# A decoder layer on eight cores: the mixer's tiles in reversed order, convolution work between the key products

**Profiler page.** How to read it: one execution, slowest core, us unless ns; L and a number is a source line. 1 busy time by engine, 2 the same in 40 slices (tenths; PEclk the granted TensorE clock), 3 DMA queues, 4 the chain that set the end, 5 groups by cost and what they waited for, 6 DMA issues and landing times. The chain is left out here.

```text
span 1089.3 us, 12586 instructions; the slowest of 8 cores (1073.7 to 1089.3 us)
## 1 busy us (share of the span) xinstructions
PE 1042.3 (96%) x4600; PEld 857.0 (79%) x4600; DVE 798.4 (73%) x1067; ACT 489.7 (45%) x660; POOL 304.1 (28%) x218
## 2 busy tenths in 40 slices
PE   6999999999999999899999999999897999989997
PEld 2688888888888888678887878788796888868786
DVE  5998666575666656677668697547999998877785
ACT  4544333333333332324433675349533247766663
POOL 0607455554554553000000443002444303010000
PEclk9999999999999999999999999999887688888887
DMA  8314533344253432875576881238640258899993
GB/s 245 82 59 106 126 97 109 85 129 111 70 126 98 109 84 90 264 230 160 155 224 199 269 274 36 78 96 231 152 140 1 71 182 269 276 286 273 288 337 123
DMA packets 138605, 172.68 MB, mean 159 GB/s; under 512 B 6960, under 2 KB 91312, under 8 KB 137136
## 3 DMA queue, kind: packets, MB, share of 16 engines
q1 hardware_dynamic: 138544, 171.88, 54.6%
HBM read 151.15 MB, written 20.71 MB: 158 GB/s over the span
## 5 line engine op out<-in xcount | busy, mean ns | idle before, releaser
L2160 DVE TENSOR_TENSOR w_lo<-raw,w_hi 128x2048 fp32r<-128x2048 f32 (+1 forms) x62 | 137.8, 2254 | 17.8 <-ACT w_hi L1457 17.5
L2479 POOL TENSOR_TENSOR ws<-pw,ws 128x512 fp32r<-128x512 f32 x80 | 118.7, 1487 | 114.8 <-ACT ws L1291 84.7
L1457 ACT ACTIVATE w_hi<-raw 128x2048 fp32r<-128x2048 f32 (+1 forms) x66 | 123.3, 1891 | 46.4 <-DMA raw<-in_ffn_w_in 27.3
L2479 POOL TENSOR_TENSOR ws<-s_sum,ws 128x512 fp32r<-128x512 f32 x59 | 77.2, 1317 | 84.2 <-ACT ws L1291 84.2
L1291 ACT ACTIVATE ws<-s_sum 128x512 fp32r<-128x512 f32 x60 | 36.7, 631 | 122.8 <-DVE s_sum L1762 72.2
L1448 ACT ACTIVATE f_h<-f_raw 128x1024 fp32r<-128x1024 f32 x55 | 58.2, 1060 | 73.8 <-DMA f_raw<-in_ffn_w_out 31.9
L2217 DVE SCALAR_TENSOR_TENSOR conv<-u_c,cw,conv 128x128 f32<-128x128 f32 x240 | 89.8, 455 | 0.0
L1291 ACT ACTIVATE ws<-pw 128x512 fp32r<-128x512 f32 x84 | 52.5, 629 | 78.7 <-PE PU L763 77.4
L1886 DVE TENSOR_TENSOR f_l<-f_raw,f_h 128x1024 fp32r<-128x1024 f32 x55 | 67.3, 1231 | 22.8 <-ACT f_h L1448 22.8
L1785 DVE TENSOR_TENSOR u<-PU,u 128x512 f32<-128x512 f32 x40 | 27.6, 691 | 73.1 <-PE PU L763 73.0
L862 PE MATMUL PU<-f_h 128*128 128x512 f32 x176 | 69.9, 397 | 5.3 <-DVE f_l L1886 5.3
(11 more groups left out here) (437 smaller groups left out, 2921.2 us busy)
## 6 DMA issues: line engine op xcount, KB each, us to landing
raw<-in_ffn_w_in SPq DMA_DIRECT2D x44, 512.0 KB, 10.2
pw<-in_ffn_w_in SPq DMA_DIRECT2D x42, 512.0 KB, 8.9
raw<-in_w_mix_in SPq DMA_DIRECT2D x20, 1024.0 KB, 7.0
f_raw<-f_d SPq DMA_DIRECT2D x77, 256.0 KB, 3.8
f_raw<-in_ffn_w_out SPq DMA_DIRECT2D x66, 256.0 KB, 5.4
f_d<-s_buf SPq DMA_DIRECT2D x11, 1024.0 KB, 7.5
raw<-in_ffn_w_out SPq DMA_DIRECT2D x11, 1024.0 KB, 14.8
raw<-in_w_mix_in SPq DMA_DIRECT2D x16, 512.0 KB, 8.6
```

The lines of the kernel that those rows point to most:

```text
L1457: A(w_hi[PIECE_SLOT[p]][:, c], raw[PIECE_SLOT[p]][:, c], ACT.Copy).then_inc(piece_hi, 1)
L2160: TT_(w_lo[s][:, c], raw[s][:, c], w_hi[s][:, c], ALU.subtract).then_inc(piece_lo, 1)
L2479: PT(ws[:, i, 1, :, :], form_source(name, par), ws[:, i, 0, :, :], ALU.subtract).then_inc(form_lo, 1)
```

**Old kernel.**

| what | value |
|---|---|
| time, median of 3 runs | 1090.68 us (1090.4 to 1093.1) |
| the profiled execution: time / span of its slowest core | 1091.17 / 1089.3 us |
| spans of the eight cores | 1073.7 to 1089.3 us |
| granted TensorE clock, mean, by core | 0.939 to 0.981 |
| TensorE busy | 1042.3 us (96%) |
| VectorE busy | 798.4 us (73%) |
| ScalarE busy | 489.7 us (45%) |
| GpSimd busy | 304.1 us (28%) |
| DMA | 172.68 MB, mean 159 GB/s |

**Computes.**

```python
x = x + 0.5 * post1(swiglu_ffn(pre1(x)))
h = pre_mix(x); z = h @ w_mix_in
q, k, v, g_lr, og, cu, gates = split(z)
log_a = log_sigmoid(g_lr @ gla_w_gate_up + gla_b_gate) / 16
o = gla_chunked(q, k, v, log_a)                 # S_t = diag(a_t) S_{t-1} + k_t^T v_t, o_t = q_t S_t
y_gla = (rms_norm(o) * silu(og)) @ gla_w_proj
u = causal_depthwise_conv(ua * sigmoid(ub), 31 taps)
y_conv = silu(layer_norm(u)) @ conv_w_proj
x = x + post_mix((sigmoid(ga) * y_gla + sigmoid(gb) * y_conv) @ w_mix_out)
x = x + 0.5 * post2(swiglu_ffn(pre2(x)))        # D = 1024, D_FF = 2816, 4 heads, float32
```

**Modification.** The tiles are taken newest first, so that the own tile (now number 0) comes first in the mixer; the output phase of the first FFN addresses them in the reversed order too. Four convolution inputs, the output gate, the query and the first three decays stand between the key products, with taps beside them on VectorE; two feature blocks are in turn in the taps where it was four. The convolution's weights have places of their own and bypass the ring. A tile is split straight from the transposes' banks, and its gain sits in the key weights. The halves that GpSimd did (sums and rests of the decays, rests of past, of the v pieces) are on VectorE. The outer products of the first four blocks start with the three newest tiles.

```diff
-PIECES = [(name, i, half) for name, i in [("k", 0), ("q", 0), ("og", 0), ("og", 1)] for half in range(2)]
-PIECES += [("C", k, 0) for k in range(KT)]
+PIECES = [(name, i, half) for name, i in [("k", 0), ("og", 0), ("og", 1), ("q", 0)] for half in range(2)]
...
-BY_POOL = [p for p, (name, _, _) in enumerate(PIECES) if name == "v"]
...
+C_KB = (0, 8, 16, 24, 48, 56, 64, 72)
...
-        def facc(t):
-
+        def facc(n):
+
+            t = OWN - n
             return FACC[:, t * D:(t + 1) * D]
...
+            for n in range(TT):
+                if n:
+                    ranks(n)
+                if n == 2:
+                    logits(1)
+                keys(n)
+                if n == 0:
+                    ranks(0)
+                else:
+                    logits(0 if n == 1 else n)
+                if n == 7:
+                    decays(2)
+                if n + 2 < TT:
+                    tile_transposes(n + 2)
+                if n == 0:
+                    conv_in(0)
+                elif n == 1:
+                    conv_in(1)
+                elif n == 2:
+                    conv_in(2), conv_in(3)
+                elif n == 3:
+                    pe.wait_ge(operand_lo, lo_count("own"))
+                    half_product(("og", 0), 0)
+                elif n == 4:
+                    half_product(("og", 0), 1)
+                elif n == 5:
+                    half_product(("og", 1), 0), half_product(("og", 1), 1)
+                elif n == 6:
+                    half_product(("q",), 0), decays(1)
+                else:
+                    half_product(("q",), 1), decays(3)
...
+            conv_in(4), conv_in(5)
+            pe.wait_ge(*evacuated("q"))
+            head_transposes("qT", q_tok[:, :])
+            conv_in(6)
+            for n in range(4, TT):
+                decays(n)
+            conv_in(7)
...
+            outer((0, 1), (6, 5, 4), True, False), outer((2, 3), (6, 5, 4), True, False)
             for d in range(4):
-                outer(d)
+                outer((d,), (3, 2, 1, 0), False, True)
...
+            rank_rest(2), taps(20), tile_rest(4), taps(34), conv_glu(2), taps(46), conv_glu(3)
...
+            rank_rest(7), after_rest(3), taps(112), kd_rest(1), taps(124), decay_keys(2), kd_rest(2), decay_keys(3)
+            log_sum(1)
...
+            taps(134)
             outer_rest(0)
-            taps(67, 83)
+            past_rest(2)
             outer_rest(1)
-            taps(83, 97)
+            lo_upto(piece("v", 0, 0))
             outer_rest(2)
-            taps(97, 107)
+            taps(140)
             outer_rest(3)
+            past_rest(3)
+            lo_upto(piece("v", 0, 1))
...
-            taps(151, 180)
             lo_upto(through("ga", 0))
-            taps(180, KT * TAPS)
+            taps(210)
+            lo_upto(through("ga", 1))
+            taps(TAPS * KT)
             lo_upto(through("gb", 0))
...
-            pool.wait_ge(la_ready, 2)
-            for n, t in enumerate(reversed(range(OWN - 2))):
-                after = la[:, OWN - 1, :] if t == OWN - 3 else za[:, 3 + t, :]
-                if n > 0:
-                    pool.wait_ge(la_after, n)
-                PT(za[:, 2 + t, :], after, la[:, t + 1, :], ALU.add).then_inc(la_after, 1)
...
-            for p in BY_POOL:
-                lo(p)
+            pool.wait_ge(o_done, N_OUT)
+            pool.memset(rankT[:, :, :, :].bitcast(F32), 1.0).then_inc(rank_one, 1)
```

More of the change, by code:

```diff
@@ L84, in piece_landed @@
 def piece_landed(p):
-    return sum(32 if PIECES[q][0] in ("C", "in") else 16 for q in range(p + 1) if PIECE_SLOT[q] == PIECE_SLOT[p])
+    return sum(32 if PIECES[q][0] == "in" else 16 for q in range(p + 1) if PIECE_SLOT[q] == PIECE_SLOT[p])
 def piece_before(p):
@@ L128, with hi_count, lo_count @@
 BANK_OF = dict(BANK_USES)
[L131 to L150, removed]
+HI_ORDER = [("tile", 0, 0), ("tile", 0, 1), ("own",), ("tile", 1, 0), ("tile", 1, 1)]
+HI_ORDER += [("tile", _n, _part) for _n in range(2, TT) for _part in range(2)] + [("tri",)]
+HI_ORDER += [("la", 1), ("la", 2), ("la", 3), ("after", 3), ("kd", 1), ("kd", 2), ("kd", 3), ("after", 4)]
+HI_ORDER += [(_name, _n) for _n in (4, 5, 6, 7) for _name in (("la",) if _n == 4 else ("la", "after"))]
+HI_ORDER += [("past", 0), ("past", 1)] + [("kd", _n) for _n in (4, 5, 6, 7)] + [("past", 2), ("past", 3)]
+HI_ORDER += [("M", _d) for _d in range(KT)] + [("oT", _k) for _k in range(KT)] + [("conv", 0), ("conv", 1)]
+HI_ORDER += [("yT", 0), ("yT", 1)] + [("x2T", _k) for _k in range(KT)] + [("hidT", _j) for _j in range(FB // 2)]
+def hi_count(*name):
+    return HI_ORDER.index(name) + 1
+LO_ORDER = [("own",)]
+LO_ORDER += [("la", 1), ("la", 2), ("la", 3), ("after", 3), ("kd", 1), ("kd", 2), ("kd", 3)]
+LO_ORDER += [("la", 4), ("after", 4), ("la", 5), ("after", 5), ("la", 6), ("after", 6), ("la", 7), ("after", 7)]
+LO_ORDER += [("past", 0), ("kd", 4), ("kd", 5), ("kd", 6), ("kd", 7), ("past", 1), ("past", 2), ("past", 3)]
+def lo_count(*name):
+    return LO_ORDER.index(name) + 1
 def last_result(p):
     name, i, _ = PIECES[p]
-    return {"k": ("K", OWN), "q": ("q",), "v": ("S", i), "mo": ("m", i), "dn": ("f", 1)}.get(name, (name, i))
+    return {"k": ("K", TT - 1), "q": ("q",), "v": ("S", i), "mo": ("m", i), "dn": ("f", 1)}.get(name, (name, i))
 def turn(*name):
@@ L510, in lo_done @@
         def lo_done(p, part=0):
[L512 to L513 removed]
+            return piece_lo, p + 1 + part
         def hi_done(p, part=0):
[L517 removed]
+            return piece_hi, p + 1 + part
         def quarter_done(name, count, k):
@@ L632, in load_piece @@
                 ks = slice(4 * half, 4 * half + 4)
-                if piece_before(p) is not None:
+                if name == "v" and i == 1:
+                    sp.wait_ge(*full("C", 5 + 2 * half))
+                elif name == "og" and i == 0:
+                    sp.wait_ge(*full("C", 1 + 2 * half))
+                elif piece_before(p) is not None:
                     sp.wait_ge(*released(piece_before(p)))
@@ L641, in load_piece @@
                     sp.wait_ge(conv_act, KT)
[L642 to L645, removed]
+                if name == "in":
                     for a in range(2):
@@ L683, in out_phase @@
                         residual(l // 2 - 30)
[L684 to L687, removed]
+                    if l in (74, 76):
+                        sp.wait_ge(t_sum, 4 * NM)
+                        load_c((l - 74) // 2)
             sp.dma_start(cols[:, 0:VROWS], cols_c).then_inc(cols_in, 16)
@@ L714, in _ @@
             sp.dma_start(tri[:, :, :], tri_c).then_inc(tri_in, 16)
-            sp.wait_ge(x_new, TT)
-            for p in range(2, N_EARLY):
+            sp.wait_ge(x_new, 5)
+            residual(7)
+            for p in range(2, piece("q", 0, 1) + 1):
+                load_piece(p)
+            for k in range(4, KT):
+                sp.wait_ge(*released(piece("k", 0, k // 6)))
+                load_c(k)
+            for p in range(piece("v"), N_EARLY):
                 load_piece(p)
@@ L931, in product_of @@
                         k = 4 * half + kk
-                        if between and k == KT - 2:
+                        if between and k == KT - 4:
                             between()
@@ L963, in _ @@
                 for k in range(KT):
[L964 to L969, removed]
-                                         tile_hl[t % 2][:, k, :, :].rearrange("p a n -> p (a n)"), start=(k == 0), stop=(k == KT - 1))
@@ L971, in _ @@
-                done(last, "G", t)
-                if t + 2 < TT:
-                    tile_transposes(t + 2)
-            product_of(("q",), own)
-            for t in range(TT):
-                claim("L", t)
-                pe.wait_ge(*evacuated("G", t))
-                if t == 0:
-                    pe.wait_ge(gate_step, 4)
-                pe.matmul(bank("L", t), rankT[:, t, 0, :], gate_w[:, :], start=True, stop=False)
-                done(pe.matmul(bank("L", t), rankT[0:6 * RANK, t, 1, :], gate_w[0:6 * RANK, :], start=False, stop=True), "L", t)
@@ L986, in _, with logits @@
-            for i in range(2):
-                product_of(("og", i), own)
+                    if k % 4 == 0:
+                        pe.wait_ge(*evacuated("T", n, k // 4))
+                    last = pe.matmul(bank("G", n)[:, 0:2 * P], rank_w[:, k, :],
+                                     tile_hl[n % 2][:, k, :, :].rearrange("p a n -> p (a n)"), start=(k == 0), stop=(k == KT - 1))
+                done(last, "G", n)
+            def logits(n):
+                claim("L", n)
+                pe.wait_ge(*evacuated("G", n))
+                if n == 0:
+                    pe.wait_ge(gate_step, 4)
+                pe.matmul(bank("L", n), rankT[:, n % 2, 0, :], gate_w[:, :], start=True, stop=False)
+                done(pe.matmul(bank("L", n), rankT[0:6 * RANK, n % 2, 1, :], gate_w[0:6 * RANK, :], start=False, stop=True), "L", n)
@@ new lines, in conv_in @@
+            def conv_in(k):
```

(220 more changed lines are left out.)

417 lines of the change are left out of this document (192 added, 225 removed).

**Estimate beforehand.** Between key and outer products, TensorE and then VectorE were taken as the near bound. Gains of 4 us (decays) and 8 us (VectorE), 12 us, plus 3 us for the clock, gave 1075.5 us, range 1060 to 1092 us.

**After the run.** Change in run time: -3.1%.

The changed kernel takes 1058.22 us (median, lowest 1052.84) where the kernel before takes 1091.89 us in the same comparison: a ratio of 0.9693, with a 95% interval of 0.9667 to 0.9719. In a few executions of either kernel one die ran at a lower granted clock and longer (1143 us for the changed one); the medians in this document contain such executions, the ratios and their intervals leave them out.

What follows compares the result with a forecast made beforehand.

Steps and rivals of the forecast that it cites:

- VectorE bounds the outer products: Outer-product stretch, slowest core: VectorE, full of convolution taps with no idle time (20.00 of 20 us), sets its end.
- VectorE would have 8 us less to do there: Outer products: 57 taps at 0.37 us leave (21 us); v halves (9 us) and past tiles (4 us) arrive; 8 us remain.
- 8 us would contain the 6.8 us wait for R: Outer products, slowest core: VectorE's 8 us saving holds TensorE's 6.8 us wait for R, which is not added.
- the decays' wait of 4.2 us goes: Key products, slowest core: decays no longer run as a chain with nothing beside it; TensorE's 4.2 us wait is taken off.
- transfers and clock pace the end, and all moves as a whole: After the outer-product stretch: weight transfers pace full-clock cores, the clock paces slow ones; both move earlier as a whole.
- 3 us had been counted for the clock: After 770 us: with fewer gaps the clock may stay up; cores that kept it end 9 to 15 us sooner; 3 us counted.
- each key product between fills might lose 2 us: Key products: eight stand between waiting transposes, rank products and fills; 2 us each, 16 us, gives 1095 us; slower chance 0.17.

**Why the kernel gained more than was forecast.**

**Main cause.** VectorE set the pace from the first outer product to the last convolution tap (on core 0 it was busy for 103.5 of 104 us there), and the change freed it in two ways. First, it took away GpSimd operations that blocked the taps: the sum of the 240 taps that read two tensors fell from 89.8 to 64.6 us when GpSimd's halves alone were moved to VectorE, in the old order, and the kernel became 11 us faster (1075.2 against 1086.5 us). Putting the rests of past and the halves of v back on GpSimd in the new order made it 10 to 12 us slower (a ratio to the kernel before of 0.9799 instead of 0.9693 and 0.9711). Second, 57 taps went ahead of the outer products; putting them back behind cost 16 to 18 us (0.9856). With both undone the kernel took 1079.4 us against 1056.8 us beside it. So these two are 22.6 of the 30.7 us gained in that comparison, and they are nearly all of what was gained between the first outer product and the second FFN (169.9 us before, 141.9 after, 167.1 with both undone, means of the eight cores). The other 8 us came mainly in the key products ahead of it and were not taken apart.

**That VectorE bounds the outer products: right.** The stretch from the first outer product to the second FFN fell from 169.2 to 142.0 us on the slowest core. Work of VectorE moved or slowed there came back for the most part as a wait of TensorE: ten taps slowed by 12.3 us gave a wait of 9.3 us, and 57 taps (15 us) put back gave waits of 10.1 and 2.6 us. In the changed kernel the bound has moved: TensorE of core 0 is busy for 80.0 of 81 us there.

**That VectorE would have 8 us less to do there: wrong, and this is the step that failed.** The forecast took 21 us of taps off and put 9 us of v halves and 4 us of past tiles on. The 13 us were right: v halves take 2.29 us and past tiles 2.02 us on VectorE. It priced a tap at its mean of 0.37 us and took that as a property of the tap. A free tap costs 0.27 us from start to start (14 in 3.75 us); the rest was waiting for GpSimd, in nine of the 248 taps. So the 57 taps moved were worth 15 us and not 21, and 30 us of held taps went away, about 18 us of them behind the first outer product, which the sum did not have. GpSimd's halves, 5.7 us each, stood among the rows read, and were used only as work to be moved. The mean of 455 ns was not compared with a tap that ran alone, though 68 taps in 18 us, after GpSimd's last half, were in the same trace.

The Trainium skill has the mechanism in SBUF — State Buffer, section "SBUF: two separate sides": VectorE and GpSimd share a port pair under an exclusive lock, held for a whole instruction, and VectorE needs it when an operation reads two inputs from SBUF while the GpSimd operation reads SBUF too. The traces agree: the slowed taps read two tensors in SBUF, seven took 2.9 to 4.7 us while the median stayed at 346 ns, and without GpSimd work beside them the maximum was 359 ns. The section names another kind too, operations in a mode that uses both ports; the first tap of each block, which reads one tensor and the column of taps, was held as well (two in 4.35 us beside GpSimd, in 0.60 us without), and no run tells which kind it is.

**That 8 us would contain the 6.8 us wait for R (VectorE's operand for the attention's levels): wrong in size.** The wait was 6.8 to 7.9 us on the six cores whose lower clock made TensorE late as well. Core 0, which was never at 0.81, waited 14.4 us for R and 7.4 us more for weights that VectorE split behind the last taps. In the kernel before both kinds of core needed about 170 us for the stretch (169.2 us on the slowest core, 171.3 us on core 0), which is what a stretch bound by VectorE looks like; its length was not to be read from the wait of one core.

**That the decays' wait of 4.2 us goes: right, and more.** From the last product of the first FFN to the first outer product the slowest core took 121.8 instead of 134.5 us. Its waits there fell from 8.1 to 1.7 us, and its mean granted clock rose from 0.95 to 1.00. A wait of 4.9 us put in by hand lowered the clock to about half for 8 us and cost about 2 us beyond its length. Against that, the last product of the first FFN came 1.5 us later on core 0 and 10.0 us later on the slowest core, with longer waits for the lo part of that FFN's operand (12.8 us instead of 7.6 on the slowest core); that was not foreseen, and no run tells whether the convolution's earlier loads are behind it.

**That transfers and clock pace the end, and all moves as a whole: right for the last stage, wrong ahead of it.** The last stage took 113.7 instead of 118.3 us on the slowest core; 3 us had been counted for the clock. On core 0 it went the other way: 112.3 us at the full clock before, 116.3 us after, where the clock stood at 0.81 from 960 us on. By these figures 0.81 costs about 4 to 6 us there. In the stretch that VectorE bounds it cost little before: the cores at 0.81 needed no longer for it than the others. But what lies between the last tap and the second FFN did not only move: it took 59.1 instead of 71.4 us on the slowest core, and core 0's wait of 7.4 us for the weights behind the last taps is gone.

**That each key product between fills might lose 2 us: did not come.** Between 678 and 800 us TensorE waited 1.7 us in two pieces.

**What to carry to other kernels.**

Before a mean is used as the price of an operation, look at its minimum, median and maximum: here a maximum of thirteen times the median was a wait and not work, and it went away with its cause. Where VectorE is the bound, elementwise work on GpSimd need not be free: here 54 us of it cost VectorE about 36 us (30 us on the taps, 6 us on the decays' rests), where VectorE does the same work in 24 us. Free the bounding engine in the stretch that it bounds, and read how far it is the bound from several cores.

**What the runs showed of the hardware.**

A tap of 128x128 that reads two tensors in SBUF takes 0.35 us alone and up to 4.67 us beside a GpSimd tensor operation; 14 taps took 11.73 us beside two of them, and two of the 14 took 3.99 and 4.67 us of it. GpSimd's own halves took 4.5 to 7.9 us for what VectorE does in 2.29 us.

After a TensorE wait of 4.9 us the granted clock was 0.5 to 0.6 for about 8 us and then 1.0 again. A gap put in by hand like this did not bring the lasting 0.81 that six cores of the kernel before showed from about 790 us on; two cores of the changed kernel showed 0.81 from about 960 us on. What brings it is not shown.
